# Last expert block of a decoder kernel: one down unit ahead of its gate/up step, three behind it

**Profile.** One profiled execution on the slowest core, in us unless ns is written; L12 is line 12 of the kernel. 1 busy time (PEld: TensorE's weight loads), 2 busy tenths in 40 slices (PEclk: granted clock), 3 DMA queues, 4 the chain that ended last, 5 costly groups with the idle time before them and its releaser, 6 DMA issues.

```text
span 1316.4 us, 21214 instructions
## 1 busy us (share of the span) xinstructions
PE 1257.6 (96%) x8585; PEld 716.6 (54%) x8585; DVE 574.7 (44%) x1112; ACT 294.6 (22%) x509; POOL 13.7 (1%) x35
## 2 busy tenths in 40 slices
PE   8999999999999999998999999899999998999997
PEld 8999889999984344333343333333333333343332
DVE  5898899987646223222232222222322222232231
ACT  5453444455451111110011010101100111011111
POOL 1000000000000000000000000000000000000000
PEclk9999999999999999999999999999999999999999
DMA  9753354457698999999999999999999999999995
GB/s 324 226 169 128 127 171 148 131 190 228 240 381 315 413 436 433 428 431 429 430 431 433 431 433 433 432 432 431 430 431 432 431 432 435 432 431 423 428 429 233
DMA packets 77885, 467.48 MB, mean 355 GB/s; under 512 B 4375, under 2 KB 62279, under 8 KB 63287
## 3 DMA queue, kind: packets, MB, share of 16 engines
q1 hardware_dynamic: 77456, 466.79, 86.6%
q10 hardware_dynamic: 391, 0.16, 0.0%
HBM read 465.89 MB, written 1.05 MB: 355 GB/s over the span
## 4 chain that ended last, share of the span: by engine, by line
PE 63%; DMA 34%; DVE 2%; issue 1%; ACT 0%; DVEq 0%; SPq 0%; ACTq 0%
PE pb L805 17%; DMA work<-in_w_gate_up 9%; PE pb L832 9%; DMA work<-in_w_down 9%; DMA late_w<-in_w_gate_up 6%; PE pb L561 6%; PE pb L562 6%; PE pb L563 6%; DMA split_w<-in_w_down 4%; PE pb L862 2%; DMA split_w<-in_w_gate_up 2%; DMA late_w<-in_w_down 2%; PE pb L720 2%; PE pb L751 2%; PE pb L646 1%; PE pb L648 1%
## 5 line engine op out<-in xcount | busy, mean ns | idle before, releaser
L1654 DVE TENSOR_SCALAR work<-pb 64x512 f32<-64x512 f32 x64 | 43.7, 683 | 526.0 <-PE pb L812 524.9
L805 PE MATMUL pb<-work,ubuf 128*64 128x512 f32 x992 | 220.3, 597 | 19.7 <-DMA work<-in_w_gate_up 19.7
L561 PE MATMUL pb<-parts,whi 128*128 128x256 f32 (+1 forms) x640 | 184.6, 288 | 0.7 <-DVE parts L1216 0.7
L562 PE MATMUL pb<-parts,whi 128*128 128x256 f32 (+1 forms) x640 | 182.4, 285 | 0.0
L563 PE MATMUL pb<-parts,wlo 128*128 128x256 f32 (+1 forms) x640 | 182.3, 285 | 0.0
L805 PEld LDWEIGHTS pb<-work,ubuf 128*64 128x64 f32 x992 | 74.3, 137 | 152.6 <-issue 152.4
L1205 DVE TENSOR_TENSOR wlo<-work,whi 128x1024 fp32r<-128x1024 f32 x104 | 126.6, 1224 | 36.5 <-ACT whi L970 36.2
L970 ACT ACTIVATE whi<-work 128x1024 fp32r<-128x1024 f32 x104 | 109.4, 1058 | 121.9 <-PE pb L563 97.9
L805 PE MATMUL pb<-late_w,ubuf 128*64 128x512 f32 x576 | 127.2, 593 | 8.0 <-DMA late_w<-in_w_gate_up 8.0
L832 PE MATMUL pb<-work,ubuf 128*64 128x512 f32 x576 | 131.2, 597 | 2.7 <-DMA work<-in_w_down 1.3
L561 PEld LDWEIGHTS pb<-parts,whi 128*128 128x128 f32 x640 | 120.7, 189 | 3.6 <-issue 3.1
(11 more groups left out here) (249 smaller groups left out, 1312.8 us busy)
## 6 DMA issues: line engine op xcount, KB each, us to landing
work<-in_w_gate_up SPq DMA_DIRECT2D x28, 4096.0 KB, 30.7
split_w<-in_w_gate_up SPq DMA_DIRECT2D x14, 4096.0 KB, 30.8
late_w<-in_w_gate_up SPq DMA_DIRECT2D x13, 4096.0 KB, 30.8
work<-in_w_down SPq DMA_DIRECT2D x12, 4096.0 KB, 29.0
work<-in_w_in SPq DMA_DIRECT2D x40, 1024.0 KB, 5.2
late_w<-in_w_down SPq DMA_DIRECT2D x7, 4096.0 KB, 29.0
split_w<-in_w_down SPq DMA_DIRECT2D x7, 4096.0 KB, 29.0
work<-in_w_down SPq DMA_DIRECT2D x11, 2048.0 KB, 19.8
```

Of the source, the lines that this page charges most:

```text
L561: pe.matmul(o, wh, xh, start=first, stop=False)
L562: pe.matmul(o, wh, xl, start=False, stop=False)
L805: ins = pe.matmul(pb[u * SLOTS:(u + 1) * SLOTS, bank, :], xT[:, 2 * i + k, :], w[:, k, u * HID:(u + 1) * HID], start=(i == 0 and k == 0), ...
L1654: dve.tensor_scalar(hg, pb[0:SLOTS, 4 + s, :], LIMIT, None, ALU.min).then_inc(min_rdy, 1)
```

**Timings so far.**

| what | us |
|---|---|
| three runs | 1318.26, 1319.75, 1317.97 |
| median | 1318.26 |
| the profiled execution, its own time | 1318.11 |
| its span, first to last instruction | 1316.4 |
| granted TensorE clock, mean | 0.998 |

**Reference program.**

```
hgu = xb @ w_gate_up[e] + b_gate_up[e]          # 1024 -> 2048
h_gate, h_up = split(hgu)
h_gate = min(h_gate, 7);  h_up = clip(h_up, -7, 7)
act = h_gate * sigmoid(1.702 * h_gate) * (h_up + 1)
y   = act @ w_down[e] + b_down[e]               # 1024 -> 1024
out[token] += y * gate_weight
```

**Change tried.** Only the last block is changed, on four engines. PE: scatter, `turn_gates`, `turn_act(0)`, `down_bias`, one down unit, then `hidden(1)`, one down unit, `turn_act(1)`, two down units. ScalarE: the sigmoid stands behind `act_turned(0)`. VectorE: `slots_hot(last)` stands ahead of `activate(1, ...)`, which waits for one unit more. SyncE: the same eight units are loaded in the new order, seven DMAs in place of five, each when its own last place has been used; each has a semaphore of its own.

```diff
-        end_in = [sem(f"end_in{i}") for i in range(2)]
+        end_in = [sem(f"end_in{i}") for i in range(7)]
...
-            reload(rounds, 0, el, w_gu, 4)
-            reload(rounds, 2, el, w_gu, 6)
-            reload(rounds, 4, el, w_dn, 0)
-            sp.wait_ge(w_used, LOADS * rounds + (FIXED * LOADS - 2 * AHEAD + 6 + 2))
-            for i in range(2):
-                sp.dma_start(place_at(AHEAD + 6 + i), expert_src(el, w_dn, 0)[:, (2 + i) * 2 * D:(3 + i) * 2 * D]).then_inc(end_in[i], 16)
+
+            def last_load(n, count, of, q, i, done):
+
+                sp.wait_ge(w_used, LOADS * rounds + (FIXED * LOADS - 2 * AHEAD + n + count))
+                sp.dma_start(place_at(AHEAD + n, count), expert_src(el, of, q)[:, i * 2 * D:(i + count) * 2 * D]).then_inc(done, 16)
+
+            last_load(0, 1, w_dn, 0, 0, end_in[0])
+            last_load(1, 2, w_gu, 1, 0, end_in[1])
+            last_load(3, 1, w_gu, 1, 2, end_in[2])
+            last_load(4, 1, w_gu, 1, 3, end_in[3])
+            last_load(5, 1, w_dn, 0, 1, end_in[4])
+            last_load(6, 1, w_dn, 0, 2, end_in[5])
+            last_load(7, 1, w_dn, 0, 3, end_in[6])
...
-            def last_unit(i):
-
-                def at(n):
-                    if n < 6:
-                        return later_unit(i)(n)
-                    pe.wait_ge(end_in[n - 6], 16)
-                    return place_at(AHEAD + n)
-                return at
+            def last_unit(n):
+                pe.wait_ge(end_in[(0, 1, 1, 2, 3, 4, 5, 6)[n]], 16)
+                return place_at(AHEAD + n)
...
-            first_half(last, last_unit(rounds), False)
-            second_half(last, last_unit(rounds), 4)
+            pe.wait_ge(hotT_rdy, last + 1)
+            pe.wait_ge(y_rdy, last + 1)
+            scatter().then_inc(scat_done, 1)
+            pe.wait_ge(min_rdy, 2 * last + 2)
+            pe.wait_ge(clip_rdy, 2 * last + 2)
+            pe.wait_ge(gh_rdy, 2 * last + 2)
+            turn_gates()
+            turn_act(0, 2 * last + 1)
+            pe.wait_ge(sel_rdy, last + 1)
+            down_bias()
+            pe.wait_ge(at_rdy, 2 * last + 1)
+            down(0, last_unit, 0, 0)
+            hidden(1, last_unit, 1, last + 1, 2 * last + 1)
+            down(0, last_unit, 4, 1)
+            turn_act(1, 2 * last + 2)
+            pe.wait_ge(at_rdy, 2 * last + 2)
+            down(1, last_unit, 6, 0)
+            down(1, last_unit, 6, 1)
...
-            sigmoid(2 * last + 2)
             slot_gates(last)
             act_turned(0, 2 * last + 1)
+            sigmoid(2 * last + 2)
             act_turned(1, 2 * last + 2)
...
-            activate(1, 2 * last + 2, LOADS * last + 8)
             slots_hot(last)
+            activate(1, 2 * last + 2, LOADS * last + 9)
```

More of the change, by code:

```diff
@@ L874, in _, with first_half @@
             last = pe.value_load(nblocks[0:1, 1:2], min_val=NE - 1, max_val=MAXB - 2)
[L876 to L880, removed]
-                hidden(1, at, 0, b + 1, 2 * b + 1)
[L882 to L890, removed]
+            def first_half(b, at, first=False):
+                hidden(1, at, 0, b + 1, 2 * b + 1)
+                pe.wait_ge(hot_rdy, 2 * b + 4)
+                if first:
+                    pe.wait_ge(xr_rdy, 4)
+                gather()
+                pe.wait_ge(hotT_rdy, b + 1)
+                pe.wait_ge(y_rdy, b + 1)
+                scatter(start=first).then_inc(scat_done, 1)
                 pe.wait_ge(min_rdy, 2 * b + 2)
@@ L894, in first_half @@
                 turn_gates()
-                if more:
-                    pe.wait_ge(xt_rdy, b + 2)
+                pe.wait_ge(xt_rdy, b + 2)
                 turn_act(0, 2 * b + 1)
@@ L909, in whole @@
             def whole(b, at, first=False):
-                first_half(b, at, True, first)
+                first_half(b, at, first)
                 pe.wait_ge(gslot_rdy, b + 1)
```

**Predicted.** PE was taken to bind the last block, with DMA close behind. The profiled 1318.11 us plus 1.35 (0.84 of stall down to about 0.1; 1.26, 0.22, 0.46 and 0.2 added) gave 1319.5, range 1318.0 to 1320.9.

**Effect.** Change in run time: +0.18%.

| | before | after |
|---|---|---|
| median of 20 runs each, us | 1318.24 (1317.74 to 1320.06) | 1321.02 (1318.23 to 1322.61) |
| profiled execution, us | 1318.11 | 1318.96 |
| its mean granted clock | 0.998 | 0.995 |

The ratio is 1.0018, with an interval of 1.0012 to 1.0024: slower by 0.2%, 2.8 us by the medians. The forecast was 1319.5, with 1320.9 as the range's upper end. The ratio, put on the 1318.26 of before that the forecast started from, gives 1320.6; the median as it stands, 1321.02, is 0.1 us beyond that end. The profiled execution is 0.85 us slower than that of before, the median 2.8, and the runs of after scatter over 4.4 us. Two things have to be explained, and the profile shows the first.

A forecast was written before the change was run, and what follows sets the result against it.

The forecast's parts named there:

- eight steps: Last block, from the first scatter's end at 1289.09 to the last two down units' end at 1307.7: costs 1.35 us.
- the activation ready: Half 1's activation, after the gate/up step: takes 2.98 us, covered by 1.72, so PE stands 1.26; ready at 1302.7.
- Step 5: PE's start after VectorE's activation of half 1, before the second turning: 0.22 us taken, lower end 0.04.
- The terms as printed: Last block's cost: 0.84 us of stall goes, down to about 0.1; 1.26, 0.22, 0.46 and restarts of 0.2 come.
- Now only one down unit covers it: After the gate/up step: 1.72 us of down work covers half 1's activation of 2.98, so PE stands 1.26 us.
- The loads: Last block's seven DMAs: 2.45 us per MB, smallest margin 2.7 us where it was 0.5; two more DMAs cost nothing.
- The rival of a late load: Last block's loads: slower or out-of-order 1 MB DMAs, beyond 4 us of delay, put the time over 1321; chance 0.02.
- table load: ScalarE in the last block: another table load behind a wait costs 1.28 us, giving 1320.8; chance 0.06.
- Faster: Last block: larger load margin wins if the stream lags, at most 0.85 us, near 1317.3, or PE overlaps better; chance 0.06.
- The clock: PE's clock falls between the second and the last two down units, adding 5.6 us, to 1325.1; chance 0.03.
- 2.6 is nearer to the 2.2 that did nothing than to 4: PE's 2.6 us of waits and turning before the last two down units, judged against 2.2 (full clock) and 4 (fell).
- dearer restarts: PE's three restarts in the last block: another 0.1 us each would make the cost 1.65 us.

The follow-up runs named there:

- two units as cover: Changed kernel with all four gate/up units ahead of all four down units, so two down units cover half 1's activation: median 1317.57 us, tail 16.71.
- waits filled in size: Changed kernel with 5 and 1 idle matmuls written before and after the turning of half 1: medians 1319.46 and 1319.57 us.
- first gates-late run: Changed kernel with four gate/up units ahead of the down units and the gates behind the second turning, first series: median 1317.49 us.

**Why the prediction was right, and where not.**

**The sum was right**, for the executions it described. Seven of its eight steps came within 0.02 us: the first down unit 1.61 us behind the scatter (1.6), it took 1.94, gate/up and bias 7.10, the activation ready 2.99 behind them (2.98), turning 0.64 (0.62), ScalarE's copy 0.45 (0.46), the last two units 3.68 (3.66). Step 5, TensorE's start after VectorE, was mis-sized: 0.22 from the weight load that waited for VectorE in the block before, where 1302.35 to 1302.39 is 0.04, the lower end that I had kept. The terms as printed (0.84 less 0.1 gone; 1.26, 0.22, 0.46 and 0.2 come) add to 1.40 and the steps to 1.37, where the prediction says 1.35; the tail's cost was 1.24. "Now only one down unit covers it" was the point of the change's loss, and the run with two units as cover took just that away.

**The loads** went as reckoned: the gate/up pair 2.9 us ahead of its use, the last unit 3.5 us (3.8 reckoned). The rival of a late load did not occur, and splitting the DMAs cost nothing. **No table load** came in: the seven of before stand at the same places. The Trainium skill, page "ScalarE activation tables: per-element evaluation and per-set limits", section "Table sets in the compiler and the runtime", has the compiler place loads by greedy longest run; a block of two copies and a sigmoid needed none, which fits it. **Faster** by the larger margin: not seen.

**The clock was misjudged**, and it is the step that failed: "2.6 is nearer to the 2.2 that did nothing than to 4", chance 0.03, left out of the sum and of the range. That the median still came out at the range's upper end is luck: the end was built of a table load and of dearer restarts, and neither occurred. The lull was 2.42 us in the profiles (1303.24 to 1305.66), and the clock fell in two of three profiled executions of the changed kernel. I had read the two durations, one that did no harm and one that did, as ends between which a threshold lies. But the 2.2 was seen in one execution, and TensorE worked through most of it (gates, turning, bias) and stood for 0.84 us only, where the new lull has 1.80 of waiting; the 4 was seen at the kernel's end; and the runs show that executions of one kernel differ: with the same 2.42 us the clock fell or stayed. So a single profile without a fall bounds nothing, and the rival should have had a chance for each execution. Its price was wrong to the other side. I charged 5.6 us for two down units and the scatter at half speed; the clock was back at full about 3.4 us after it fell, before the weighing, so only the down units paid, 1.55 and 1.70 us.

The trace of before already held both the chance and the price. In its expert blocks TensorE stands for about 2.0 us on a load again and again. Two of these waits, in the timeline of TensorE:

```profile
708.71 8.78 PE L805 MATMUL pb<-work,ubuf 128*64 128x512 f32 x32 [2.02 <-DMA work<-in_w_gate_up]
...
825.27 7.09 PE L805 MATMUL pb<-work,ubuf 128*64 128x512 f32 x32 [2.01 <-DMA work<-in_w_gate_up]
```

Behind the first the clock was at 0.50 from about 709.1 to 712.5, and the gate/up step took 1.69 us more; behind the second, a wait as long, it stayed full. Of the five waits of 2.01 or 2.02 us in that trace one was followed by a fall; of the five of 2.01 to 2.03 in the changed kernel's first profile, two were. In the blocks this costs next to nothing, since the next wait for a load is the shorter for it (0.50 in place of 1.83 us); in the tail nothing takes it up.

The two together give the result. Of 38 executions of the changed kernel, 8 took 1318.2 to 1319.4 and 30 took 1320.2 or more, with none between; of 22 with the waits filled in size, 18 stayed under 1320.0. With 1.24 for the waits and 1.6 in most executions the median is some 2.8 above before, which is what was measured. Filling took the median back to +1.2 to +1.4 at an unchanged tail of 18.48, and the two profiles with a fall have just the missing 1.55 and 1.70 us in their down units: the low clock behind the lull is the rest. The Trainium skill's page "TensorE: Matmul & The Clock Gate", section "Part 4: PE-mode transpose", says that transposes do not count as busy in the same way. The lull here was 1.33 us of waiting, the turning's 0.6 (a matmul and three transposes), and 0.47 of waiting, and the clock fell 0.3 us ahead of its end in one profile and 0.6 us behind it in the other, which fits; no run took the transposes out, so it is not shown.

**Open**: what decides, in an execution, whether the clock falls. Two longer stretches, 3.2 us in the order of before and 3.6 us in the changed one, kept a full clock in their one profile each. A fall that comes while TensorE still waits would be partly free, which could explain why a longer lull did not cost more; that is argued, not shown. That the low clock accounts for each of the upper 30 executions is inferred from the two that were profiled. Also open is how large a share of the upper 30 executions owes part of its time to the kernel's start, which was 1.4 us slow in the profile of the first gates-late run for the same reason, in a place that the change does not touch.

**What to carry to other kernels.**

When a unit of work is moved ahead of a step, ask what it covered behind it: here 1.72 us of matmuls left the one place where an activation of 3 us had to be hidden, and went to where nothing waited. Write down each wait's cover before and after, in us, and reorder so that the sum of covers behind the longest dependency is largest; short matmul work that nobody needs soon (the gates) belongs in the remaining hole. And a wait of TensorE's costs more than its length where it brings the clock down for what follows; look at the spread of many runs, since one profile may miss it, and look in the trace at hand for other waits of that length and what the clock did behind each of them.

**What the runs showed of the hardware.**

- TensorE's clock fell to 0.50 at the end of a lull of 2.42 us of waits and turning, in two of three profiles of one kernel, and was low for about 3.4 us (1305.4 to 1308.8 and 1305.2 to 1308.6). Idle matmuls in the two waits left it full in the three profiles taken of them.
- A bare wait of 2.0 us brought it down as well, in one of five such waits of the kernel before and two of five of the changed one; the 32 matmuls behind it then took 8.78 us in place of 7.09.
- The clock is also low between about 12 and 19 us in two of fourteen profiles. There the first scatter of the last blocks ended at 1290.48 and 1290.89, in the other twelve between 1288.71 and 1289.85.
- TensorE starts within 0.05 us of VectorE's or ScalarE's result when nothing else holds it.
- A float32 matmul (not a transpose) of 128 columns with 128 rows stands as two matmuls in the trace, 0.126 us each in a row of them.
